# Reordering the start of a product-form MLP and its reloads, on one Trainium2 core

### What does this kernel compute?

```python
x = x + g1 * mix
h = rms_norm(x, p['norm2_gain'][l]) * (1.0 + sc2) + sh2
ff = jnp.square(jax.nn.relu(h @ p['w_ff1'][l])) @ p['w_ff2'][l]
x = x + g2 * ff
...
y = rms_norm(x, p['final_gain'])
```

### What does the change do?

Seven things change, and no arithmetic. (1) The spread matmuls of rows 2 and 3 are issued after step k=4 of the plain pair instead of k=6. (2) ScalarE copies all four spread rows at the place where the helper was defined, ahead of the first rounding of a combination; it then rounds t1, t3, the weights of pair 1, t2, t4 and the first weight sum, and rounds the other three sums after the context and plain blocks of pair 0. (3) VectorE makes the residues of t1 and t3, then t4, then the weight sums and the residue of the weights, the residue of t2, the first sum's residue, the context scaling (now after all rows), the residue of t4, and the plain blocks. (4) TensorE waits for the first three residues before product 1 of pair 1. (5) In the last pair the store of the context block is ahead of the reload of hidden blocks 0 and 1. (6) x comes back in three transfers (rows 0-1, 2-3, 4-7) instead of eight, with three semaphores, and rows 0-1 behind the hidden blocks. (7) The load of the final gain is issued ahead of the wait for the last stores instead of behind the first group's loads.

```diff
--- before.py
+++ after.py
@@ -635,7 +635,7 @@
             four(n) for n in ("read", "scaled", "relu", "made", "stored"))
         self.ctx_made, self.ctx_stored = sem("ctx_made"), sem("ctx_stored")
         ring = lambda n: [sem(f"{n}{s}") for s in range(self.RING)]
-        self.hid_in, self.down_in, self.x_back = ring("hid_in"), ring("down_in"), [sem(f"x_back{i}") for i in range(KT)]
+        self.hid_in, self.down_in, self.x_back = ring("hid_in"), ring("down_in"), [sem(f"x_back{i}") for i in range(3)]
         self.unit_full, self.unit_added = ([sem(f"{n}{u}") for u in range(4)] for n in ("unit_full", "unit_added"))
 
 
@@ -816,7 +816,7 @@
                     latent(s, k)
             if k in (0, 1):
                 self.square_sums(pe, KT - 2 + k)
-            if k in (3, 6):
+            if k in (3, 4):
                 for j in (0, 1) if k == 3 else (2, 3):
                     pe.wait_ge(self.inverted, 1)
                     if j >= 2:
@@ -833,13 +833,12 @@
         self.context_product(pe, p, q, 0)
         if after_plain:
             pe.wait_ge(self.rstd_ready, 5)
+            pe.wait_ge(self.t_ready, 3)
         else:
             pe.wait_ge(self.p1_copied, p - 1)
             pe.wait_ge(self.u2_made, p - 1)
         self.product(1, q).then_inc(self.full1, 1)
         pe.wait_ge(self.s_ready, summed + 1)
-        if after_plain:
-            pe.wait_ge(self.t_ready, 2)
         self.product(6, q).then_inc(self.full6, 1)
         pe.wait_ge(self.s_ready, summed + 2)
         if after_plain:
@@ -850,7 +849,6 @@
         self.context_product(pe, p, q, 1)
         pe.wait_ge(self.s_ready, summed + 3)
         if after_plain:
-            pe.wait_ge(self.t_ready, 3)
             pe.wait_ge(self.read[12], 1)
         else:
             pe.wait_ge(self.u3_made, p - 1)
@@ -1024,9 +1022,8 @@
             sp.wait_ge(self.full4, p - 1)
             for f in range(2):
                 self.load_down(sp, f, f)
-            sp.wait_ge(self.s_ready, 4 * p)
-            self.load_x(sp, 0)
         self.store_block(sp, 21, p - 1)
+        self.store_context(sp, p)
         if last:
             sp.wait_ge(self.full5, p)
             for n in (11, 12, 21, 22):
@@ -1034,9 +1031,8 @@
             sp.wait_ge(self.ctx_stored, 16)
             for f in range(2):
                 self.load_hidden(sp, f, f)
-            self.load_x(sp, 1)
-        self.store_context(sp, p)
-        if last:
+            sp.wait_ge(self.s_ready, 4 * p)
+            self.load_x(sp, 0)
             sp.wait_ge(self.full7, p)
             for f, slot, turn in self.tiles(0, True)[:3]:
                 self.load_down(sp, f, slot)
@@ -1044,14 +1040,15 @@
             self.store_block(sp, n, p)
         if last:
             sp.wait_ge(self.full3, p)
-            for k in (2, 3):
-                self.load_x(sp, k)
+            self.load_x(sp, 1)
         self.store_block(sp, 12, p)
 
 
 
     def load_x(self, sp, i):
-        sp.dma_start(self.x[:, i, :], self.g.x_scratch[:, i * TOKENS:(i + 1) * TOKENS]).then_inc(self.x_back[i], 16)
+        rows = ((0, 2), (2, 4), (4, KT))[i]
+        sp.dma_start(self.x[:, rows[0]:rows[1], :].rearrange("p k t -> p (k t)"),
+                     self.g.x_scratch[:, rows[0] * TOKENS:rows[1] * TOKENS]).then_inc(self.x_back[i], 16)
 
     def load_hidden(self, sp, f, slot):
         sp.dma_start(self.hid[slot][0][:, :], self.g.hidden[ds(f), :, :].rearrange("a p n -> p (a n)")
@@ -1139,11 +1136,11 @@
         last = self.PAIRS - 1
         self.over_pairs(sp, lambda p, q, end=False: self.sync_pair(sp, p, q, end))
         self.store_block(sp, 21, last)
+        sp.dma_start(self.gain[:, :], a["final_gain"].broadcast_to([P, D_MODEL])).then_inc(self.gain_in, 16)
         for n in (11, 12, 21, 22):
             sp.wait_ge(self.stored[n], 16 * self.PAIRS)
         sp.wait_ge(self.ctx_stored, 16 * self.PAIRS)
-        for k in range(4, KT):
-            self.load_x(sp, k)
+        self.load_x(sp, 2)
 
         def group(g, tiles, following):
             if first(g):
@@ -1154,8 +1151,6 @@
                 self.load_hidden(sp, f, slot)
                 if not (first(g) and i < 3):
                     self.load_down(sp, f, slot)
-            if first(g):
-                sp.dma_start(self.gain[:, :], a["final_gain"].broadcast_to([P, D_MODEL])).then_inc(self.gain_in, 16)
         self.over_groups(sp, group)
         for i, c in enumerate(self.y_order()):
             t = c * P
@@ -1174,7 +1169,7 @@
             for j in range(KT // 2):
                 nc.scalar.activation(t[:, j, :], g.x[:, j, t0:t0 + self.HALF], ACT.Copy, scale=g.amp2[:, j, 1:2]
                                      ).then_inc(self.xa, 1)
-        def spread_rows(j):
+        for j in range(4):
             act.wait_ge(self.spread, j + 1)
             bank = g.bank[self.SPREAD_BANKS[j % 2]]
             t0 = j * self.QUARTER - CTX
@@ -1190,24 +1185,21 @@
                        (self.h_raw[:, 0:4, CTX + 2 + self.HALF:], self.right(4)[0]))
             nc.scalar.activation(hi[:, :, :], raw[:, :, :], ACT.Copy).then_inc(self.t_hi_ready, 1)
         combination_hi(1, 4)
+        combination_hi(3, 8)
         self.weights_hi(act, 1, 1)
-        spread_rows(0)
-        spread_rows(1)
         combination_hi(2, 12)
+        combination_hi(4, 16)
         act.wait_ge(self.x_spilled, 16)
-        for i in range(4):
-            self.sum_hi(act, 1, i)
-        spread_rows(2)
-        spread_rows(3)
-        combination_hi(3, 12)
+        self.sum_hi(act, 1, 0)
         for s in range(2):
             self.context_bias(act, 0, 0, s, self.CTX_BANKS[s])
-        combination_hi(4, 16)
         for s in range(2):
             self.context_relu(act, 0, 0, s)
         for n in (11, 12, 21, 22):
             act.wait_ge(self.read[n], 1)
             self.relu_after(act, n, 0, 0)
+        for i in (1, 2, 3):
+            self.sum_hi(act, 1, i)
         self.over_pairs(act, lambda p, q, end=False: self.scalar_pair(act, p, q, end))
         self.relu_square(act, 21, self.PAIRS - 1, 1)
 
@@ -1307,34 +1299,33 @@
             make(t2[:, j, :], j + 4, 1, t1[:, j, :])
         dve.wait_ge(self.t_made, 12)
         combination_lo(1, 1)
-        dve.wait_ge(self.x_spilled, 16)
-        self.sums_of_weights(dve, 1, 1)
-        self.weights_lo(dve, 1, 1)
+        combination_lo(3, 2)
         for j in rows:
             dve.wait_ge(self.b12_free, j + 1)
             make(t4[:, j, :], j + 4, 0, t2[:, j, :])
         dve.wait_ge(self.t_made, 16)
-        combination_lo(2, 2)
+        dve.wait_ge(self.x_spilled, 16)
+        self.sums_of_weights(dve, 1, 1)
+        self.weights_lo(dve, 1, 1)
+        combination_lo(2, 3)
         self.sum_lo(dve, 1, 0)
-        dve.wait_ge(self.rstd_ready, 1)
+        dve.wait_ge(self.rstd_ready, 5)
         for s in range(2):
             self.scale_context(dve, 0, s, self.CTX_BANKS[s])
-        combination_lo(3, 3)
-        dve.wait_ge(self.rstd_ready, 5)
+        combination_lo(4, 4)
         for i, (n, b) in enumerate(zip((11, 12, 21, 22), sum(self.PLAIN_BANKS, ()))):
             dve.wait_ge(self.plain_full, i + 1)
             nc.vector.tensor_tensor(self.c[n][:, :], g.bank[b][:, :], self.rstd_of(n), ALU.mult).then_inc(self.read[n], 1)
         for i in (1, 2, 3):
             self.sum_lo(dve, 1, i)
-        combination_lo(4, 4)
         self.over_pairs(dve, lambda p, q, end=False: self.vector_pair(dve, p, q, end))
         self.finish_block(dve, 21, 4, self.PAIRS - 1, self.c[21])
 
         def add(n, u, last=False):
             m, b = self.place(u, last)
             t0, tn = TOK_BLOCKS[b]
-            if first(n) and b == 0:
-                dve.wait_ge(self.x_back[m], 16)
+            if first(n) and b == 0 and m in (0, 2, 4):
+                dve.wait_ge(self.x_back[m // 2], 16)
             dve.wait_ge(self.unit_full[u % 4], n * self.PER + u // 4 + 1)
             xs = self.x[:, m, t0:t0 + tn]
             nc.vector.scalar_tensor_tensor(xs, self.unit_bank(u)[:, 0:tn], g.m(40 + m, int(b > 0)), xs, ALU.mult, ALU.add
```

### Where does the old version spend its time?

One profiled execution on the slowest core, in us unless ns is written; L12 is line 12 of the kernel. 1 busy time (PEld: TensorE's weight loads), 2 busy tenths in 40 slices (PEclk: granted clock), 3 DMA queues, 4 the chain that ended last, 5 costly groups with the idle time before them and its releaser, 6 DMA issues.

```text
span 1761.0 us, 30968 instructions
## 1 busy us (share of the span) xinstructions
PE 1673.0 (95%) x13028; PEld 1399.8 (79%) x13028; DVE 943.3 (54%) x1355; ACT 650.0 (37%) x932; POOL 0.2 (0%) x4
## 2 busy tenths in 40 slices
PE   7799999889999999499999999999999999999997
PEld 5577787768777877497688888888878888888886
DVE  5712643653365346656686665666575444444436
ACT  3423236423643272417474445444442220122103
POOL 0000000000000000000000000000000000000000
PEclk7899999989999999699999999999999999999999
DMA  8454234323433243720052222222372220122102
GB/s 341 184 190 148 67 130 145 132 85 113 160 117 116 81 169 96 273 62 26 25 189 90 88 99 107 82 90 97 123 284 108 108 108 29 79 107 108 54 1 120
DMA packets 62270, 208.20 MB, mean 118 GB/s; under 512 B 8784, under 2 KB 17488, under 8 KB 60752
## 3 DMA queue, kind: packets, MB, share of 16 engines
q1 hardware_dynamic: 57120, 185.35, 29.1%
q10 hardware_dynamic: 5040, 21.22, 2.9%
HBM read 144.40 MB, written 62.13 MB: 117 GB/s over the span
## 4 chain that ended last, share of the span: by engine, by line
PE 49%; DVE 1%; DMA 1%; ACT 0%; issue 0%; SPq 0%; DVEq 0%
PE bank L95 16%; PE bank L97 16%; PE bank L96 16%; DMA hid_raw<-hidden 0%; PE bank L1269 0%; DVE hid_lo L1078 0%; DMA hidden<-c 0%; PE bank L711 0%; DVE x L1340 0%; DVE y_tok L1368 0%; DVE down_lo L1084 0%; DVE c L890 0%; DVE c L892 0%; PE bank L824 0%; SPq L1054 0%
## 5 line engine op out<-in xcount | busy, mean ns | idle before, releaser
L95 PE MATMUL bank<-h_hi,in_lo 128*128 128x512 f32 (+1 forms) x768 | 290.8, 379 | 12.1 <-issue 9.2
L96 PE MATMUL bank<-h_lo,in_hi 128*128 128x512 f32 (+1 forms) x768 | 277.8, 362 | 0.0
L95 PE MATMUL bank<-hid_hi,down_lo 128*128 128x512 f32 (+1 forms) x768 | 274.7, 358 | 3.0 <-DVE x L1340 1.5
L97 PE MATMUL bank<-h_hi,in_hi 128*128 128x512 f32 (+1 forms) x768 | 277.2, 361 | 0.0
L97 PE MATMUL bank<-hid_hi,down_hi 128*128 128x512 f32 (+1 forms) x768 | 273.1, 356 | 0.0
L96 PE MATMUL bank<-hid_lo,down_hi 128*128 128x512 f32 (+1 forms) x768 | 272.8, 355 | 0.0
L1340 DVE SCALAR_TENSOR_TENSOR x<-bank,mod,x 128x512 f32<-128x512 f32 (+1 forms) x216 | 142.1, 661 | 226.6 <-PE bank L97 226.5
L1698 ACT ACTIVATE mx_stage<-bank 128x512 f32<-128x512 f32 (+1 forms) x96 | 49.9, 523 | 351.8 <-PE bank L97 347.9
L95 PEld LDWEIGHTS bank<-h_hi,in_lo 128*128 128x128 f32 x768 | 149.1, 194 | 37.9 <-issue 14.9
L96 PEld LDWEIGHTS bank<-h_lo,in_hi 128*128 128x128 f32 x768 | 149.7, 195 | 24.4 <-issue 5.5
L97 PEld LDWEIGHTS bank<-h_hi,in_hi 128*128 128x128 f32 x768 | 149.4, 195 | 21.9
(11 more groups left out here) (233 smaller groups left out, 2601.3 us busy)
## 6 DMA issues: line engine op xcount, KB each, us to landing
proj<-mx_stage ACTq DMA_DIRECT2D x32, 640.0 KB, 5.7
hid_raw<-hidden SPq DMA_DIRECT2D x32, 640.0 KB, 7.1
in_raw<-in_w_in SPq DMA_DIRECT2D x32, 512.0 KB, 6.3
mx_ada_raw<-in_w_ada_rest SPq DMA_DIRECT2D x32, 512.0 KB, 5.1
up_raw<-in_w_ff SPq DMA_DIRECT2D x32, 512.0 KB, 4.3
hidden<-c SPq DMA_DIRECT2D x64, 256.0 KB, 2.0
down_raw<-in_w_ff SPq DMA_DIRECT2D x32, 512.0 KB, 7.2
ada<-in_w_ada SPq DMA_DIRECT2D x8, 1024.0 KB, 20.7
```

Of the source, the lines that this page charges most:

```text
L95: nc.tensor.matmul(out, w_lo, x_hi, start=start, stop=False)
L96: nc.tensor.matmul(out, w_hi, x_lo, start=False, stop=False)
L97: return nc.tensor.matmul(out, w_hi, x_hi, start=False, stop=stop)
```

### How fast was the old version?

| | |
|---|---|
| time, median of 3 (lowest, highest) | 1761.95 us (1760.77, 1762.74) |
| the profiled execution: own time, span | 1762.74 us, 1761.0 us |
| TensorE matmul busy | 1673.0 us, 95% |
| VectorE, ScalarE busy | 943.3 us (54%), 650.0 us (37%) |
| mean granted TensorE clock | 0.97 |
| TensorE idle from 860 to 960 us (start of the MLP) | none shown |
| TensorE idle from 1280 to 1400 us (start of the down projection) | 3.0 us (1.05 us of it before 1300) |
| DMA from 1302 to 1318 us, where x and hidden blocks are read | some 420 GB/s |

### What happened to the run time?

Change in run time: +0.8%.

The changed kernel takes 1775.15 us (median of 4 runs, 1773.74 to 1776.69), the kernel before 1761.36 us in the same comparison: a ratio of 1.008 with a 95% interval of 1.0063 to 1.0095, so slower by 14.1 us (11.1 to 16.7 us, the interval times 1761.36). The profiled executions are 1775.35 us (span 1773.6) and 1762.74 us (span 1761.0), 12.6 us apart. The 28 executions of the changed kernel on record have a median of 1775.1 us (1770.24 to 1781.02).

The account below looks back on a forecast made before the run. The prediction took TensorE to set the time where the change acts: a 7.4 us stall, 1.7 for the clock, 0 to 1 for weight sums, 0 to +1 for reloads and -0.5 to 0 for x sum to +9, 1771 us (1765.5 to 1775).

Parts of the forecast that it names:

- this stall: TensorE ahead of pair 1's first context matmul: waits for scaled context sums at 922.7 instead of 915.14, about 7.4 us.
- a rounding at 904.9: ScalarE's first rounding of a combination, put behind all four spread copies: starts near 904.9 and ends at 906.8, before 894.96.
- no slack later: TensorE in the later pairs: nothing leaves its work and it has no idle time in which to catch up.
- a step of the plain pair: Plain pair of MLP weights: about 3.5 us a step, from spread rows at 899.79 and, three steps later, 911.44.
- about 904: Arrival of the last two spread rows when issued after step k=4 of the plain pair: about 904.
- one residue of 2.3 us: VectorE's chain before the context scaling: the diff puts one more residue ahead of it, 2.3 us.
- late weight sums: Later roundings of weight sums on ScalarE: add 0 to 1 us.
- The clock's price: TensorE after the stall: lower granted clock priced at 1.7 us, from a 3.86 us stall followed by a clock of 0.55.
- the seam: Last pair, towards the down projection: later loads of hidden tiles 0 to +1 us, one x load for four -0.5 to 0.
- the first reloads in the last pair: Loads of the first two hidden tiles, now behind the context store: some 5 us later but early before, 0 to +1 us.
- fewer x transfers: Loads of x: one for four saves some issue time, -0.5 to 0 us, since bytes set that stretch.

### Why the change cost more than predicted

**Main cause, and it was foreseen.** In the start of the MLP ScalarE rounds combinations of h (t1 to t4), VectorE makes their residues and then scales the context sums of the first pair of hidden blocks, and TensorE may begin the second pair only when these sums are scaled. The change puts ScalarE's first rounding behind all four copies of the spread 1/rms rows, at 905.10 instead of 894.96. VectorE waits 7.29 us for it, so the scaled context sums come at 922.8 instead of 915.1, and TensorE stands still for 7.7 us. The prediction forecast this stall as 7.4 us, from a rounding at 904.9 and sums at 922.7. It also held that TensorE has no slack later to win it back; the distance from VectorE's reciprocal of the rms to ScalarE's last context bias, which is the up projection, grew by 10.2 us of the 12.6 us between the two profiles, and with the start alone changed by 10.1 us. With t1, the weights and t2 rounded ahead of the copies and t3's residue moved behind the scaling, the stall was gone and the kernel took 1761.2 us (ratio 1.0008, interval 0.9996 to 1.002).

**One reading in it was off.** The prediction took a step of the plain pair as 3.5 us, from spread rows at 899.79 and 911.44 that lie three steps apart. These give 3.9 us a step. Its "about 904" for the last spread rows is not 899.79 plus 3.5 either, but it was right by 0.2 us (904.23, a step of 4.6 us behind 899.61), so that part of the close forecast is luck.

**How the start divides.** The prediction added one residue of 2.3 us to a late rounding. With the start alone changed, but t3's residue behind the scaling again (its rounding behind that of t2, and TensorE waiting for each residue only where it needs it), the stall was 5.5 instead of 7.7 us and the distance 1.45 us shorter; rounding ahead of the copies as well took off another 7.2 us; 1.4 us stayed. That last part fits the late weight sums, for which TensorE waits 1.2 us there; the prediction had given them 0 to 1 us. It was read from the trace, and no run put those roundings back alone. In the changed kernel itself TensorE shows no wait for them. The shares depend on the order in which parts are put back: with the roundings early the sums were scaled 1.8 us before TensorE needed them, so the residue of 2.3 us alone would, as an estimate, have stalled it by some 0.5 us. No run tried that.

**The clock's price was too small, in part by chance.** The prediction charged 1.7 us for the clock behind the stall, from one 3.86 us stall of the kernel before with a window at 0.55. After the 7.7 us stall the clock was at 0.50 for some 5.3 us of work (922.93 to about 928.2), which at half speed is 2.6 us of lost work; 7.7 and 2.6 give the 10.2 us of the distance within 0.1 us. But the same 3.9 us stall is followed by 2.8 to 3.2 us of work at low clock in four of the eight profiled kernels and by 5.5 to 6.1 us in the other four, which is 1.4 to 1.6 and 2.7 to 3.1 us lost. One row could not give the price. The Trainium skill, "TensorE: Matmul & The Clock Gate", Part 1, names two states of the clock, half and full rate, that depend on how busy the engine has been; this trace agrees, with 0.50 and 1.00, and mixtures only in rows of the table that span a change.

**The step that failed: the seam.** The prediction said that the first reloads in the last pair may come 5 us later at a cost of 0 to 1 us, because they were early before, and that fewer x transfers would save up to 0.5 us. About those blocks it was right: TensorE waits 1.0 us for the residues of hidden blocks 0 and 1 before and 1.1 us after. But the change also puts the store of the context block, for which SyncE has to wait, ahead of them, and the reasoning stopped at the transfers that move and did not ask what stands behind them. Before, 2.0 MB (two hidden blocks and a row of x) were issued 2.9 us ahead of the last context bias and another row of x 9 us before that; after, the DMA engines moved nothing from 1284 to 1292 us, and from 1293.9 on two hidden blocks, four rows of x, three weight tiles and the block stores came together, at 365 GB/s on average up to 1314 (234 to 438 by windows of 2 us). The last store, which all later reloads wait for, was issued 15.4 us behind the last context bias in both, but took 8.10 us to land instead of 5.45: behind its issue the DMA engines were near full use for some 2 us before and for some 7 us after. Hidden block 2 is reloaded behind it, and from its rounding to the end of the span it is 448.3 to 448.5 us in all eight profiled kernels, so its delay shows in full: +2.5 us from the last context bias to the end. The seam changed alone took 1763.82 us (ratio 1.0018, interval 1.0007 to 1.003), and with nothing but the context store put back behind the reloads 1760.08 us (1.0006, interval 0.9994 to 1.0018), the store at 5.17 us. The gain load put back instead left the store at 7.54 us. So the order of the reloads is shown as the cause; that the store is slow because it shares the DMA engines with them is read from that. The Trainium skill, "DMA: Bandwidth & Descriptors", Queues, rings and completion order, says that each engine consumes the descriptors of a queue's ring in ring order; the run with the gain load put back agrees, since what is issued behind the store (the gain, 0.4 us later) hardly changed when it lands (7.74 to 7.54 us), while what is issued ahead of it did.

**The saved issues gave nothing that shows.** From the release of the reloads to the rounding of hidden block 2 it is 10.07 to 10.62 us in the four profiled kernels with four x transfers and 10.27 to 10.45 us in the four with one. In the kernel before the DMA engines moved 416 to 428 GB/s from 1306 to 1318 (49 and 371 in the two windows from 1302 to 1306, so the "some 420 GB/s" given for 1302 to 1318 holds for the later part). That the bytes set the time and the issues were hidden fits this, and the lower end of the forecast saving, 0 to 0.5 us, was right.

**Sum.** Forecast: 7.4 + 1.7 + (0 to 1) for the start and about 0 for the seam, +9 us, 1771 us with a range up to 1775. By the two profiles it was 10.2 and 2.5, with 0.2 us less ahead of the reciprocal, together 12.6 us. The median of the timed runs, 1775.15 us, lies just above the range: right direction and main cause, the clock 0.9 us too cheap and the seam, given as -0.5 to +1 us, missed by 1.5 to 3 us. The timed runs differ by more than the two profiles (13.8 us, and nearly 16 us against the 1759.3 and 1759.7 us that the kernel before took in the later comparisons); this rest of 1 to 3 us is not assigned to a cause.

### What carries over to other kernels?

Ahead of an in-order engine's wait, list what stands behind it and who waits for that: here four small copies that wait for TensorE held back roundings that needed nothing from them. When loads are moved later "because they were early", count the bytes that they now share the link with, and look for a store behind them that other loads wait for. When the start of the program jitters, compare distances between two events of a stage and not positions in the span, and compare the distance in several kernels before a difference of tenths is called a gain.

### What was not expected of the hardware?

The same 3.9 us stall ahead of the late projection, in code that no kernel here changes, was followed by low clock of different length: in the kernel before to about 851.8, in the changed one to about 853.2, with a stall that ended 1.7 us earlier. By windows of TensorE (length, PE busy, PEclk, DMA share, GB/s), before, and then after:

```profile
848.00:850.00 2.00, 1.02 (x5) 0.60 0.05 4
850.00:852.00 2.00, 2.00 (x8) 0.55 0.94 354
852.00:854.00 2.00, 2.00 (x11) 1.00 0.44 170
...
```

```profile
848.00:850.00 2.00, 2.00 (x8) 0.50 0.85 264
850.00:852.00 2.00, 2.00 (x6) 0.50 0.65 260
852.00:854.00 2.00, 2.00 (x9) 0.69 0.02 8
```

From VectorE's first addition behind that stall to its reciprocal it is 42.0 to 42.2 us in four of the eight profiled kernels (the one before, the seam alone, the context store put back, the roundings first) and 43.3 to 43.5 us in the other four, a difference of up to 1.5 us. All of it lies ahead of the first changed instruction, and one of the slower four has the start of the kernel before, so it reads as chance in each execution; with one profile of each kernel that is not shown. The Trainium skill, "TensorE: Matmul & The Clock Gate", Part 1, says that the number of slow matmuls at the start of a kernel varies from run to run of one kernel; these rows are like it, for a restart within the program. In contrast, the distance from the reciprocal to the last context bias is 388.63 to 388.65 us in all four profiled kernels with the start as before.
